# A decoder trunk on eight cores: pooling two feature chunks at a time, earlier release of convolution weights, and a new order of the v tiles

## The chip, the cores and the metric

The kernel runs on all 8 cores of one Trainium2 chip. Each core serves one prompt of 2048 tokens and 16 sample tokens, with the same weights, and the cores exchange nothing. The metric is the device time of the slowest core in microseconds, over a whole inference step of four layers.

## What is computed

Activations stand as features x tokens (8 chunks of 128 features, 2064 tokens). Layers 0 and 2 mix by pooling and by a spatial gate, layers 1 and 3 by a short convolution; each layer then cross-attends into 256 memory tokens. Cut to what matters here:

```
# layers 0, 2
z = h @ w_in; xa, ga, u, v, gb = split(z)                  # 1024 features each
pooled[:, group g] = trailing mean of xa over w_g - xa     # w = 2, 4, 8, 16; 256 features (2 chunks) a group
ya = (pooled @ pool_map[g]) * pool_scale * silu(ga)
vn = rms_norm(v, sgu_g)                                    # also an output for the sample tokens
yb = u * (tril(w_s) @ vn in chunks of 128 tokens + b_s) * silu(gb)
out = [ya, yb] @ w_out
# layers 1, 3
z = h @ w_in; bg, cg, xc, g = split(z)                     # 2048 features each
y = conv3(cg * xc); out = (bg * y * silu(g)) @ w_out
```

## The kernel before

Each engine has one program, written out by hand, and runs it in order; waits are on semaphores. `T.sig` names what an instruction signals, and `q.wait_ge(*T.at(...))` waits for it.

**Weights** come in units of 512 KB (as bf16) into 8 slots of WB. GpSimd's queue loads unit after unit (`load`, L1352); a unit waits until the one that had its slot was given back by `release`, which notes how far TensorE has come. A slot goes to the unit that stands next in the order of release. `odd_layer` takes four units per pair of feature chunks (cg, xc, bg, g) and one for the memory projection, and gives back all four after the pair's last token block.

**PSUM** has 8 banks. `next_bank` hands out banks 0 to 5 in a ring, and `open_bank` waits for what freed the bank last, which `group` (L348, one product of 8 matmuls over a token block, 5 blocks of 512, 512, 512, 256 and 272 tokens) and others write down in `free`. `next_pair` takes two banks at once.

**v tiles** (`even_layer`): 17 tiles of tokens in order, the last with the 16 sample tokens. Per tile TensorE projects (`v_proj`, L413, 32 matmuls), ScalarE takes the norm (L761 to L767), VectorE multiplies (`v_norm`, L983, and for the samples L981 before it as the output rows), TensorE mixes two tiles later (`v_mix`, L428), and VectorE adds the bias into YA (`v_bias`, L993, and L998 for the samples, eight short instructions). On VectorE the tile loop runs `v_norm(ti)`, in layer 0 some parts of h (`h_chunk`, L909), and then `v_bias(ti - 2)`. The projection frees its pair at "v normed", the mix at "v bias", so `v_proj(ti)` waits for `v_bias(ti - 4)`. After tile 16 and mixes 14 and 15 come the gate groups gb and u; the mix of tile 16 stands after the first pair of them.

**Pooling** (`pool`, groups with window 16, 8, 4, 2 in that order): TensorE makes xa for two feature chunks, then ga for two, and ScalarE copies xa into XA (f32, with 16 halo columns) and the gate into YA. VectorE sums by doubling (L1025; 4, 3, 2 or 1 dependent sums between two scratch buffers PT1 and PT2) and writes the pooled block (L1034), first for chunk 0 and then for chunk 1. TensorE's map of block b stands after the xa and ga of block b + 1 (`ya_map`), and waits for the pooled block and for a bank, which the multiply `ya` (L1068) frees. For the first block there are two short head instructions per chunk (L1032, L1039), and for the last the sample columns (L1043 to L1048).

**Convolution**: ScalarE copies cg, VectorE multiplies by xc (L1137), ScalarE applies the first tap ("conv 0"), VectorE adds two taps (L1158), and multiplies by bg (L1163) and by silu(g) (L1167). In the first step of an odd layer the scale for the norm of token block 4 (`norm_rs`) stands on ScalarE between the cg copy and conv 0.

Of the kernel before, what the change touches and what calls it, by code (L numbers as in the profile page):

```python
# [24 lines left out]
POOL_W = (2, 4, 8, 16)  # L25
NW = 8
# [72 lines left out]
def build_program():  # L99
# [27 lines left out]
    with ExitStack() as st:  # L127
# [49 lines left out]
        PT1 = SCR[:, 2112:2640]  # L177
        PT2 = SCR[:, 2640:3168]
# [20 lines left out]
        PTOK = EOb[:, 0:1024]  # L199

# [76 lines left out]
        def pe_program(pe):  # L277
# [140 lines left out]
            def v_mix(i, ti):  # L418
                m = 128 if ti < 16 else NS
                vn = VN[ti % 3][0:m, :]  # L420
# [12 lines left out]
            def even_layer(i):  # L433
# [6 lines left out]
                for ti in range(17):  # L440
                    v_proj(i, ti, w)
                    for what, pairs in SUMS.get(ti, []) if i == 0 else []:
                        for p in pairs:
                            norm_pair("mem", 0, p) if what == "mem" else norm_pair(0, what, p)
                    flush()
                    if ti >= 2:
                        v_mix(i, ti - 2)
                for u in w:
                    release(u)
                v_mix(i, 15)  # L450
                for pr in range(4):
                    wg, wu = weights(), weights()
                    for jj in range(2):
                        cc = pr * 2 + jj
                        for b in range(5):
                            group(("gb", i, cc, b), wg, jj * 128, h_block(b), b, ("gb silu", i, cc, b))
                            group(("u", i, cc, b), wu, jj * 128, h_block(b), b, ("yb", i, cc, b))
                            if cc == 0 and b == 0:
                                v_mix(i, 16)
# [33 lines left out]
            def odd_layer(i):  # L493
                for half in range(2):
                    for pr in range(4):
                        w = [weights() for _ in range(4)]
                        for jj in range(2):
                            fc = half * 8 + pr * 2 + jj
                            for b in range(5):
                                q.wait_ge(*T.at("h", 2 * i, b))  # L500
                                group(("cg", i, fc, b), w[0], jj * 128, h_block(b), b, ("cg copy", i, fc, b))
                                group(("xc", i, fc, b), w[1], jj * 128, h_block(b), b, ("cx", i, fc, b))
                                group(("bg", i, fc, b), w[2], jj * 128, h_block(b), b, ("bg mult", i, fc, b))
                                group(("g", i, fc, b), w[3], jj * 128, h_block(b), b, ("g silu", i, fc, b))
                        for u in w:
                            release(u)
# [168 lines left out]
        def act_program(act):  # L675
# [69 lines left out]
            def even_layer(i):  # L745
# [6 lines left out]
                for ti in range(17):  # L752
                    k = T.bank.get(("v", i, ti), 0)
                    m = 128 if ti < 16 else NS
                    vst = VST[0:m, ti % 2:ti % 2 + 1]
                    q.wait_ge(*T.at("v", i, ti))
                    if ti:
                        q.wait_ge(*T.at("v square", i, ti - 1))
                    if ti >= 2:
                        q.wait_ge(*T.at("v normed", i, ti - 2))  # L760
# [7 lines left out]
                    if i and ti == 0:  # L768
                        norm_rs(2 * i, 4)
                    if i == 0 and ti in SCALES:  # L770
                        norm_rs("mem", 0) if SCALES[ti] == "mem" else norm_rs(0, SCALES[ti])
                    if i == 0 and ti in SQUARES:
                        what, pairs = SQUARES[ti]
# [11 lines left out]
                for pos, g in enumerate(GROUPS):  # L785
                    for b in range(5):
# [16 lines left out]
            def odd_layer(i):  # L803
                cw0 = 120 + (i // 2) * 48
                for fc in range(16):
                    for b in range(5):
# [5 lines left out]
                        if e == 0:  # L812
                            norm_rs(2 * i, 4)
# [6 lines left out]
                        evict(YA[:, fc % 8, cols(b)], ("g", i, fc, b), PSA[:, k, 0:n], AF.Silu, ("g silu", i, fc, b))  # L820
                    if fc % 2:
# [77 lines left out]
        def dve_program(dve):  # L899
# [69 lines left out]
            def v_norm(i, ti):  # L969
                m = 128 if ti < 16 else NS  # L970
                k = T.bank.get(("v", i, ti), 0)
                vst = VST[0:m, ti % 2:ti % 2 + 1]
# [4 lines left out]
                if ti >= 3:  # L977
                    q.wait_ge(*T.at("v mix", i, ti - 3))
# [4 lines left out]
                dve.scalar_tensor_tensor(out=VN[ti % 3][0:m, :].rearrange("p (a b) -> p a b", a=2), in0=vps, scalar=vst, in1=gv,  # L983
# [18 lines left out]
            def pool(i, g, b):  # L1002
# [6 lines left out]
                for jj in range(2):  # L1009
                    cc = g * 2 + jj  # L1010
                    q.wait_ge(*T.at("xa copy", i, cc, b))
                    if jj == 0:
                        if e >= 2:
                            q.wait_ge(*T.at("map", i, GROUPS[(e - 2) // 5] * 2 + 1, (e - 2) % 5))
                        else:
                            q.wait_ge(*T.at("nsv stored", i))
                            q.wait_ge(*T.at("mem norm stored", DEPTH - 1))
                    if last_body:
                        q.wait_ge(*T.at(*last_body.pop()))
                    last_body.append(("pool body", i, cc, b))  # L1020
                    cur, sh, lo = x[:, jj, :], 1, 0
                    while sh < w:
                        nxt = PT2 if sh in (2, 8) else PT1
                        lo += sh
                        dve.tensor_tensor(out=nxt[:, lo:HALO + n], in0=cur[:, lo:HALO + n], in1=cur[:, lo - sh:HALO + n - sh],  # L1025
                                          op=ALU.add).then_inc(*T.sig("dve_done", "pool sum", i, cc, b, sh))
                        q.wait_ge(*T.at("pool sum", i, cc, b, sh))
                        cur, sh = nxt, sh * 2
                    h0 = 0
                    if b == 0:  # L1030
                        h0 = 16
                        dve.tensor_tensor(out=HD[:, jj, :], in0=cur[:, HALO:HALO + 16], in1=INVT[:, g, :], op=ALU.mult).then_inc(  # L1032
                            *T.sig("dve_done", "pool head", i, cc))
                    dve.scalar_tensor_tensor(out=POOLED[:, b % 2, jj, h0:n], in0=cur[:, HALO + h0:HALO + n], scalar=1.0 / w,  # L1034
                                             in1=x[:, jj, HALO + h0:HALO + n], op0=ALU.mult, op1=ALU.subtract).then_inc(
                        *T.sig("dve_done", "pool body", i, cc, b))
                    if b == 0:
                        q.wait_ge(*T.at("pool head", i, cc))
                        dve.tensor_tensor(out=POOLED[:, b % 2, jj, 0:16], in0=HD[:, jj, :], in1=x[:, jj, HALO:HALO + 16],  # L1039
                                          op=ALU.subtract).then_inc(*T.sig("dve_done", "pool body", i, cc, b))  # L1040
# [31 lines left out]
            def even_layer(i):  # L1072
# [3 lines left out]
                for ti in range(17):  # L1076
                    v_norm(i, ti)
                    if i == 0 and ti in CHUNKS:
                        b, c0, c1 = CHUNKS[ti]
# [5 lines left out]
                    if ti >= 2:  # L1085
                        v_bias(i, ti - 2)
# [5 lines left out]
                v_bias(i, 15)  # L1092
                v_bias(i, 16)
                for cc in range(8):
                    for b in range(5):
# [3 lines left out]
                        q.wait_ge(*T.at("v bias", i, 16))  # L1099
# [496 lines left out]
```

## Time and profile before

| | |
|---|---|
| median of 3 runs | 2845.46 us (2842.24 to 2846.49) |
| profiled execution | 2847.53 us |
| its span on the slowest core (core 1) | 2846.0 us |
| spans of the other cores | 2835.9, 2839.0, 2829.2, 2823.5, 2834.1, 2839.0, 2828.1 us |
| mean granted TensorE clock | 0.985 to 0.989 of full speed |
| busy on core 1 | TensorE 95%, VectorE 58%, ScalarE 32%, GpSimd 7% |

In the rows of the profile PE is TensorE's matmuls, DVE VectorE, ACT ScalarE and POOL GpSimd. A row of the timeline has its start and length in us, the engine, the line of the code, the tensors and shapes, and how many instructions it merges; in square brackets stands how long the engine had been idle and what ended that. Several executions of one kernel agree within some 0.2%.

### The profile page before, as it was taken

How to read it: one execution, taken by the hardware profiler on the slowest of the kernel's cores; microseconds unless marked ns; L12 is line 12 of the kernel's file. 1: busy time of each engine (PE TensorE's matmuls, PEld its weight loads, DVE VectorE, ACT ScalarE, POOL GpSimd, SP SyncE). 2: the span in 40 equal slices, each digit the busy share in tenths (PEclk: the TensorE clock that was granted, in tenths of full speed). 3: DMA queues.
4: the chain of work that ended last, by engine and by line, in shares of the span. 5: the costliest groups of instructions: out<-in, count | busy, mean ns of one | idle time of the engine just before them, and what ended most of it. 6: DMA issues, size and time to landing. Idle time of an engine off the chain costs nothing.

```text
span 2846.0 us, 47894 instructions; the slowest of 8 cores (2823.5 to 2846.0 us)
## 1 busy us (share of the span) xinstructions
PE 2701.4 (95%) x17296; PEld 1547.6 (54%) x17296; DVE 1642.6 (58%) x3223; ACT 902.1 (32%) x1848; POOL 199.0 (7%) x367
## 2 busy tenths in 40 slices
PE   5899999899999999998999998998999999999898
PEld 3655555445555555553486555554465555555444
DVE  3644775556655455564564348665665555556556
ACT  3410233454222032334442102334433212323354
POOL 0000001110000000010100000010100000000100
PEclk9999999999999999999999999999999999999999
DMA  8323246874222322297722122476613230334956
GB/s 202 61 57 54 41 74 97 140 122 76 42 42 46 67 41 42 41 113 138 119 73 53 31 34 51 85 126 117 119 44 68 56 56 16 63 61 60 140 96 165
DMA packets 84645, 222.51 MB, mean 78 GB/s; under 512 B 19296, under 2 KB 29664, under 8 KB 84224
## 3 DMA queue, kind: packets, MB, share of 16 engines
q0 software_dynamic: 50688, 181.43, 39.2%
q1 hardware_dynamic: 33728, 38.03, 5.2%
q8 instruction: 144, 2.36, 0.3%
q14 instruction: 85, 0.70, 0.1%
HBM read 381.20 MB, written 21.73 MB: 142 GB/s over the span
## 4 chain that ended last, share of the span: by engine, by line
PE 81%; DVE 7%; DMA 6%; ACT 3%; issue 3%; DVEq 0%; POOL 0%; ACTq 0%; SPq 0%; POOLq 0%
PE PSA L348 59%; PE PSA L559 7%; PE PSA L582 6%; PE PSA L413 3%; DMA SCR<-ck 3%; PE PSA L328 2%; PE PSA L400 1%; DVE H L909 1%; DVE SCR L1025 1%; DMA SCR<-cv 1%; DMA WB<-w_in_c 1%; PE PSA L568 1%; DMA XP<-x 1%; DVE NM L1201 1%; ACT SQF L705 1%
## 5 line engine op out<-in xcount | busy, mean ns | idle before, releaser
L348 PE MATMUL PSA<-H,WB 128*128 128x512 bf16 (+2 forms) x7680 | 1357.0, 339 | 14.0 <-DVE SCR L983 6.9
L348 PEld LDWEIGHTS PSA<-H,WB 128*128 128x128 bf16 x7680 | 752.8, 98 | 610.0 <-issue 22.3
L348 PE MATMUL PSA<-YA,WB 128*128 128x512 bf16 (+2 forms) x2560 | 461.9, 338 | 0.0
L922 DVE TENSOR_TENSOR XP<-PSA,XP 128x512 f32<-128x512 f32 (+2 forms) x480 | 280.3, 586 | 262.5 <-PE PSA L348 219.2
L683 ACT ACTIVATE SCR<-PSA 128x512 f32<-128x512 f32 (+5 forms) x320 | 164.6, 514 | 641.2 <-PE PSA L348 629.6
L348 PEld LDWEIGHTS PSA<-YA,WB 128*128 128x128 bf16 x2560 | 249.0, 98 | 196.6 <-issue 3.5
L683 ACT ACTIVATE YA<-PSA 128x512 bf16<-128x512 f32 (+1 forms) x304 | 159.3, 531 | 400.2 <-PE PSA L348 295.9
L1158 DVE SCALAR_TENSOR_TENSOR SCR<-SCR,GV 128x512 f32<-128x512 f32 (+1 forms) x320 | 206.1, 644 | 101.0 <-ACT SCR L683 83.9
L705 ACT ACTIVATE SQF<-XP 128x1024 bf16<-128x1024 f32 (+3 forms) x192 | 158.5, 843 | 285.9 <-DVE XP L922 217.5
L582 PE MATMUL PSA<-H,YA 128*128 128x512 bf16 (+1 forms) x1280 | 242.9, 337 | 2.8 <-ACT H L683 2.8
L559 PE MATMUL PSA<-YA,H 128*128 128x512 bf16 x1024 | 240.3, 389 | 1.2 <-DVE YA L1189 0.6
L909 DVE SCALAR_TENSOR_TENSOR H<-XP,GV,RS 128x512 bf16<-128x512 f32 (+3 forms) x344 | 195.2, 614 | 18.0 <-ACT RS L720 18.0
L1137 DVE TENSOR_TENSOR SCR<-PSA,SCR 128x512 f32<-128x512 f32 (+2 forms) x160 | 94.1, 588 | 187.5 <-PE PSA L348 186.8
L683 ACT ACTIVATE SCR<-SCR,GV 128x512 f32<-128x512 f32 (+1 forms) x160 | 101.8, 636 | 265.1 <-DVE SCR L1137 265.1
L582 PEld LDWEIGHTS PSA<-H,YA 128*128 128x128 bf16 x1280 | 120.8, 98 | 98.8 <-issue 13.0
L559 PEld LDWEIGHTS PSA<-YA,H 128*128 128x128 bf16 x1024 | 99.9, 100 | 129.4 <-issue 19.6
L843 ACT ACTIVATE KV<-PSA,NM 128x256 f32<-128x256 f32 x256 | 118.0, 476 | 134.0 <-DVE NM L1201 134.0
L1201 DVE TENSOR_REDUCE NM<-PSA 128x4 f32<-128x1024 f32 x64 | 78.4, 1224 | 139.6 <-PE PSA L559 139.6
L413 PE MATMUL PSA<-WB,H 128*128 128x256 bf16 (+1 forms) x1088 | 134.0, 284 | 26.1 <-DMA WB<-w_in_ab 11.9
L1025 DVE TENSOR_TENSOR SCR<-SCR 128x527 f32<-128x527 f32 (+5 forms) x200 | 119.5, 598 | 47.1 <-ACT SCR L683 29.4
L413 PEld LDWEIGHTS PSA<-WB,H 128*128 128x128 bf16 (+1 forms) x1088 | 108.1, 101 | 46.7 <-issue 29.8
L328 PE MATMUL PSA<-SQF,onesb 128*128 128x512 bf16 (+3 forms) x392 | 93.8, 331 | 36.3 <-ACT SQF L705 36.3
(106 smaller groups left out, 1684.8 us busy)
## 6 DMA issues: line engine op xcount, KB each, us to landing
SCR<-ck POOLq DMA_DIRECT2D x64, 512.0 KB, 17.4
SCR<-cv POOLq DMA_DIRECT2D x64, 512.0 KB, 8.9
WB<-w_in_c POOLq DMA_DIRECT2D x64, 512.0 KB, 11.3
WB<-w_in_ab POOLq DMA_DIRECT2D x40, 512.0 KB, 11.0
WB<-w_out_ab POOLq DMA_DIRECT2D x16, 512.0 KB, 9.0
WB<-w_k POOLq DMA_DIRECT2D x16, 512.0 KB, 7.3
WB<-w_v POOLq DMA_DIRECT2D x16, 512.0 KB, 9.3
WB<-w_q POOLq DMA_DIRECT2D x16, 512.0 KB, 15.9
```

The source lines that it names most:

```text
L328: mm = pe.matmul(PSA[:, 7, 0:width], lhsT=onesb[:], rhs=squares(n, b, p)[:, c, :], start=(p == 0 and c == 0), stop=(p == 3 and c == 1))
L348: mm = pe.matmul(PSA[:, k, 0:n], lhsT=wv[:, kc, c0:c0 + 128], rhs=src[:, kc], start=(kc == 0), stop=(kc == nk - 1))
L413: mm = pe.matmul(PSA[0:m, k + qd // 2, (qd % 2) * 256:(qd % 2) * 256 + 256], lhsT=H[:, kc, t0:t0 + m], rhs=wv[:, kc, :], start=(kc == 0), ...
L559: mm = pe.matmul(PSA[:, k + half, :], lhsT=H[:, kc, ti * 128:(ti + 1) * 128], rhs=WQK[:, kc, half * 512:(half + 1) * 512], start=(kc == 0) ...
L582: mm = pe.matmul(PSA[:, k, 0:width], lhsT=VWO[:, kc, fc * 128:(fc + 1) * 128], rhs=H[:, kc, t0:t0 + width], start=(kc == 0), stop=(kc == 7))
L683: act.activation(out=out, in_=src, func=func, scale=scale).then_inc(*T.sig("act_done", *done))
L705: act.activation(out=squares(n, b, p), in_=src, func=AF.Square).then_inc(*T.sig("act_done", "square", n, b, p))
L843: act.activation(out=E32[:, h * 256:(h + 1) * 256], in_=PSA[:, k + h // 2, (h % 2) * 256:(h % 2) * 256 + 256], func=AF.Exp, bias=NM[:, ti ...
L909: dve.scalar_tensor_tensor(out=out, in0=XP[:, kc, t0:t0 + width], scalar=gcol(gain_base(n) + kc), in1=RS[:, T.rs.get((n, b), 0), 0:width], ...
L922: dve.tensor_tensor(out=XP[:, fc, t0:t0 + width], in0=PSA[:, k, 0:width], in1=XP[:, fc, t0:t0 + width], op=ALU.add).then_inc(*T.sig("dve_d ...
L1025: dve.tensor_tensor(out=nxt[:, lo:HALO + n], in0=cur[:, lo:HALO + n], in1=cur[:, lo - sh:HALO + n - sh], op=ALU.add).then_inc(*T.sig("dve_ ...
L1158: dve.scalar_tensor_tensor(out=cv[:, 0:m], in0=cx[:, r:r + m], scalar=gcol(cw + 16 * r), in1=cv[:, 0:m], op0=ALU.mult, op1=ALU.add).then_i ...
```

## The change

1. Pooling takes both feature chunks of a group in one instruction: XA, PT1 and PT2 are seen as 128 x 2 x columns, and each sum, body and head instruction runs over both. It therefore waits for the copy of the second chunk. PT1 takes the place of both old scratch buffers, and PT2 moves into the first columns of YA; two waits guard it (the yb projection before the first pooling, the pooling of window 4 before the last group's gates).
2. In the convolution layers each of the four weight units is given back right after its own last group.
3. The v tiles run in the order VORDER, 0 to 13, then 16 (the samples), then 14 and 15. On VectorE the bias add stands ahead of the normalisation. After the last mix but one the ring of banks is moved on by two.
4. The norm's scale for block 4 in the odd layers moves behind the first g gate on ScalarE.

```
+VORDER = tuple(range(14)) + (16, 14, 15)
-        PT1 = SCR[:, 2112:2640]
-        PT2 = SCR[:, 2640:3168]
+        PT1 = SCR[:, 2112:3168].rearrange("p (j c) -> p j c", j=2)
+        PT2 = YAf[:, 0:2112].bitcast(F32).rearrange("p (j c) -> p j c", j=2)
...
-                for ti in range(17):
+                for o, ti in enumerate(VORDER):
                     v_proj(i, ti, w)
...
-                    if ti >= 2:
-                        v_mix(i, ti - 2)
+                    if o >= 2:
+                        v_mix(i, VORDER[o - 2])
                 for u in w:
                     release(u)
-                v_mix(i, 15)
+                v_mix(i, VORDER[15])
+                ring[0] = (ring[0] + 2) % 6
...
                                 group(("cg", i, fc, b), w[0], jj * 128, h_block(b), b, ("cg copy", i, fc, b))
+                                if jj and b == 4:
+                                    release(w[0])
                                 group(("xc", i, fc, b), w[1], jj * 128, h_block(b), b, ("cx", i, fc, b))
+                                if jj and b == 4:
+                                    release(w[1])
                                 group(("bg", i, fc, b), w[2], jj * 128, h_block(b), b, ("bg mult", i, fc, b))
+                                if jj and b == 4:
+                                    release(w[2])
                                 group(("g", i, fc, b), w[3], jj * 128, h_block(b), b, ("g silu", i, fc, b))
-                        for u in w:
-                            release(u)
+                        release(w[3])
...
+                        if pos == 3 and b == 0:
+                            q.wait_ge(*T.at("pool body", i, GROUPS[2], 4))
...
-                        if e == 0:
-                            norm_rs(2 * i, 4)
...
                         evict(YA[:, fc % 8, cols(b)], ("g", i, fc, b), PSA[:, k, 0:n], AF.Silu, ("g silu", i, fc, b))
+                        if e == 0:
+                            norm_rs(2 * i, 4)
...
-                for jj in range(2):
-                    cc = g * 2 + jj
-                    q.wait_ge(*T.at("xa copy", i, cc, b))
...
+                q.wait_ge(*T.at("xa copy", i, g * 2 + 1, b))
...
+                if e == 0:
+                    q.wait_ge(*T.at("yb out", i, 7, 4))
...
+                cur, sh, lo = x, 1, 0
+                while sh < w:
+                    nxt = PT2 if sh in (2, 8) else PT1
+                    lo += sh
+                    dve.tensor_tensor(out=nxt[:, :, lo:HALO + n], in0=cur[:, :, lo:HALO + n], in1=cur[:, :, lo - sh:HALO + n - sh],
+                                      op=ALU.add).then_inc(*T.sig("dve_done", "pool sum", i, g, b, sh))
...
+                dve.scalar_tensor_tensor(out=POOLED[:, b % 2, :, h0:n], in0=cur[:, :, HALO + h0:HALO + n], scalar=1.0 / w,
+                                         in1=x[:, :, HALO + h0:HALO + n], op0=ALU.mult, op1=ALU.subtract).then_inc(
+                    *T.sig("dve_done", "pool body", i, g, b))
...
-                for ti in range(17):
+                for o, ti in enumerate(VORDER):
+                    if o >= 2:
+                        v_bias(i, VORDER[o - 2])
                     v_norm(i, ti)
...
-                    if ti >= 2:
-                        v_bias(i, ti - 2)
...
-                        q.wait_ge(*T.at("v bias", i, 16))
+                        q.wait_ge(*T.at("v bias", i, VORDER[16]))
```

## Rows read from the trace of the kernel before

**Rows 1.** The page's busy times, with shares of the span.

```profile
PE 2701.4 (95%) x17296; PEld 1547.6 (54%) x17296; DVE 1642.6 (58%) x3223; ACT 902.1 (32%) x1848; POOL 199.0 (7%) x367
```

**Rows 2.** TensorE's waits over the span: total us, times, longest us.

```profile
PE PSA L328 <- ACT SQF L705: 36.3, 23, 8.2
PE PSA L601 <- DMA SCR<-ck: 32.8, 6, 9.4
...
PE PSA L348 <- DVE YA L1068: 10.2, 7, 4.2
PE PSA L413 <- DVE YA L993: 8.1, 12, 1.9
PE PSA L348 <- DVE SCR L983: 6.9, 2, 3.5
...
PE PSA L348 <- DMA WB<-w_in_c: 4.7, 4, 1.9
PE PSA L348 <- DVE SQF L1048: 3.4, 2, 1.7
...
PE PSA L348 <- DVE SCR L1158: 1.7, 2, 0.9
...
PE PSA L348 <- DVE SCR L1163: 0.5, 1, 0.5
```

**Rows 3.** Timeline of layer 0's first pooling group (window 16).

```profile
300.21 13.98 PE L348 MATMUL PSA<-H,WB 128*128 128x512 bf16 x64
...
311.48 3.12 DVE L1025 TENSOR_TENSOR SCR<-SCR 128x527 f32<-128x527 f32 x4 [0.17 <-ACT SCR L683]
...
314.71 0.69 DVE L1034 SCALAR_TENSOR_TENSOR SQF<-SCR 128x512 bf16<-128x512 f32 x1
...
329.60 1.41 DVE L1068 SCALAR_TENSOR_TENSOR YA<-PSA,GV,YA 128x512 bf16<-128x512 f32 x2 [0.18 <-DVE SCR L1053]
...
330.50 1.86 PE L348 MATMUL PSA<-SQF,WB 128*128 128x512 bf16 x4 [4.18 <-DVE YA L1068]
...
343.75 0.62 PE L348 MATMUL PSA<-SQF,WB 128*128 128x272 bf16 x4 [1.72 <-DVE SQF L1048]
```

**Rows 4.** Groups of instructions by form, over the span: busy us, mean ns.

```profile
L1025 DVE TENSOR_TENSOR SCR<-SCR 128x527 f32<-128x527 f32 x48 | 34.0, 707 | 30.2 <-ACT SCR L683 27.6 <-DVE SQF L1034 0.5
...
L1025 DVE TENSOR_TENSOR SCR<-SCR 128x271 f32<-128x271 f32 x32 | 14.0, 438 | 3.7 <-ACT SCR L683 1.7 <-DVE SQF L1034 0.4
```

**Rows 5.** Timeline of TensorE, first and last row of the last group.

```profile
415.95 13.98 PE L348 MATMUL PSA<-H,WB 128*128 128x512 bf16 x64
...
450.39 0.81 PE L348 MATMUL PSA<-YA,WB 128*128 128x512 bf16 x3
```

**Rows 6.** Windows of 1 us: busy of PE, PEld, DVE, ACT, POOL; clock; DMA.

```profile
328.00:329.00 1.00, 0.00 (x0) 0.00 (x0) 0.89 (x2) 0.00 (x0) 0.00 (x0) 0.71 0.00 0
...
335.00:336.00 1.00, 1.00 (x10) 0.77 (x9) 0.78 (x3) 0.21 (x1) 0.00 (x0) 0.88 0.00 0
...
61.00:62.00 1.00, 1.00 (x7) 0.72 (x5) 1.00 (x2) 0.00 (x0) 0.00 (x0) 0.50 1.08 375
```

**Rows 7.** Timeline of layer 2's last v tiles.

```profile
1512.04 3.65 PE L413 MATMUL PSA<-WB,H 128*128 128x256 bf16 x32 [0.19 <-DVE YA L993]
...
1516.07 3.66 PE L413 MATMUL PSA<-WB,H 128*16 128x256 bf16 x32
...
1521.77 1.27 DVE L981 SCALAR_TENSOR_TENSOR SQF<-PSA,VST,SCR 16x1024 f32<-16x1024 f32 x1 [1.61 <-ACT VST L767]
```

**Rows 8.** Timeline at the first gate pair, layers 2 and 0.

```profile
1524.38 6.33 PE L348 MATMUL PSA<-H,WB 128*128 128x512 bf16 x16 [3.47 <-DVE SCR L983]
...
132.31 3.61 PE L348 MATMUL PSA<-H,WB 128*128 128x512 bf16 x16 [3.46 <-DVE SCR L983]
...
136.31 1.23 DVE L998 TENSOR_SCALAR YA<-PSA,SCR 128x16 bf16<-128x16 f32 x8 [1.90 <-PE PSA L428]
```

**Rows 9.** Timeline of TensorE in layer 1, longest wait for convolution weights.

```profile
869.20 2.96 PE L348 MATMUL PSA<-H,WB 128*128 128x512 bf16 x13 [1.88 <-DMA WB<-w_in_c]
```

More of the change, by code:

```diff
@@ L439, in even_layer @@
                 w = [weights() for _ in range(4)]
-                for ti in range(17):
+                for o, ti in enumerate(VORDER):
                     v_proj(i, ti, w)
-                    for what, pairs in SUMS.get(ti, []) if i == 0 else []:
+                    for what, pairs in SUMS.get(o, []) if i == 0 else []:
                         for p in pairs:
@@ L767, in even_layer @@
                     act.activation(out=vst, in_=vst, func=AF.Exp, scale=-0.5).then_inc(*T.sig("act_done", "v rs", i, ti))
-                    if i and ti == 0:
+                    if i and o == 0:
                         norm_rs(2 * i, 4)
[L770 to L773, printed above, removed]
+                    if i == 0 and o in SCALES:
+                        norm_rs("mem", 0) if SCALES[o] == "mem" else norm_rs(0, SCALES[o])
+                    if i == 0 and o in SQUARES:
+                        what, pairs = SQUARES[o]
                         for p in pairs:
@@ L976, in v_norm @@
                 q.wait_ge(*T.at("sgu_g loaded", i))
-                if ti >= 3:
-                    q.wait_ge(*T.at("v mix", i, ti - 3))
+                if o >= 3:
+                    q.wait_ge(*T.at("v mix", i, VORDER[o - 3]))
                 if ti == 16:
@@ L1008, in pool @@
                     q.wait_ge(*T.at("pool pad", i, g))
-                for jj in range(2):
-                    cc = g * 2 + jj
-                    q.wait_ge(*T.at("xa copy", i, cc, b))
[L1012 to L1040, printed above, removed]
@@ new lines, in pool @@
+                q.wait_ge(*T.at("xa copy", i, g * 2 + 1, b))
+                if e >= 2:
+                    q.wait_ge(*T.at("map", i, GROUPS[(e - 2) // 5] * 2 + 1, (e - 2) % 5))
+                else:
+                    q.wait_ge(*T.at("nsv stored", i))
+                    q.wait_ge(*T.at("mem norm stored", DEPTH - 1))
+                if e == 0:
+                    q.wait_ge(*T.at("yb out", i, 7, 4))
+                if last_body:
+                    q.wait_ge(*T.at(*last_body.pop()))
+                last_body.append(("pool body", i, g, b))
@@ new lines, in pool @@
+                cur, sh, lo = x, 1, 0
[4 more added lines that the diff above has]
+                                      op=ALU.add).then_inc(*T.sig("dve_done", "pool sum", i, g, b, sh))
+                    q.wait_ge(*T.at("pool sum", i, g, b, sh))
+                    cur, sh = nxt, sh * 2
@@ L1041, in pool @@
+                if b == 0:
+                    q.wait_ge(*T.at("pool head", i, g))
+                    dve.tensor_tensor(out=POOLED[:, b % 2, :, 0:16], in0=HD[:], in1=x[:, :, HALO:HALO + 16],
+                                      op=ALU.subtract).then_inc(*T.sig("dve_done", "pool body", i, g, b))
                 if b == 4:
@@ L1075, in even_layer @@
                     h_all(0, 1)
-                for ti in range(17):
+                for o, ti in enumerate(VORDER):
+                    if o >= 2:
+                        v_bias(i, VORDER[o - 2])
                     v_norm(i, ti)
-                    if i == 0 and ti in CHUNKS:
-                        b, c0, c1 = CHUNKS[ti]
+                    if i == 0 and o in CHUNKS:
+                        b, c0, c1 = CHUNKS[o]
                         for kc in range(c0, c1):
@@ L1091, in even_layer @@
                                               op0=ALU.mult).then_inc(*T.sig("dve_done", "sgu diag", i))
-                v_bias(i, 15)
-                v_bias(i, 16)
+                v_bias(i, VORDER[15])
+                v_bias(i, VORDER[16])
                 for cc in range(8):
```

24 lines of the change are left out of this document (14 added, 10 removed).

## The prediction

> **What bounds the kernel now.** I read the page's totals first: TensorE is busy for 95% of the span and every other engine for at most 58% [rows 1]. So only time in which TensorE waits, or runs at the lower of its two clock levels, can be won. The list of what TensorE waited for [rows 2] is the second view. Its two largest entries, the squares ahead of the norm sums (36.3 us) and the cache transfers (32.8 us), are not touched. Touched are the entries of the pooling (L1068 and L1048, 10.2 + 3.4 us), of the v tiles (L993 and L983, 8.1 + 6.9 us) and of the convolution layers (w_in_c, 4.7 us, and two small ones). The third view is the order of time around those waits, and the fourth the granted clock in windows of 1 us, since a wait can be paid twice.
>
> **Pooling of both chunks in one instruction.** In the group with window 16, VectorE does four dependent sums and a body per chunk. The sums start at 311.48 and the body at 314.71 [rows 3], 3.23 us for four, or 0.807 us for one of some 525 elements. By form one lasts 707 ns at 527 elements and 438 ns at 271 [rows 4], so an element costs 1.05 ns and an instruction 0.807 - 0.55 = 0.26 us more, whatever its length. One instruction of 2 x 527 elements then costs 0.26 + 1.11 = 1.36 us, where a pair costs 1.61. I take that a second row costs nothing of its own: no row has this form with two rows of that length, so the bounds are 1.36 us and the 1.61 us of the pair, and the form is nearest to the single row. Group 16 has 25 pairs in a layer, so 6.4 us, and about 0.3 us for its two short head instructions: 6.7 us in all.
>
> Against it stands the new start: the first pooling waits for both copies, one matmul group later, 13.98 / 8 = 1.7 us [rows 5]. VectorE's chain over the group thus ends about 5.0 us earlier. Is VectorE what sets the end there? TensorE's stage without stalls can be read from the last group, 415.95 to 450.39 [rows 5], and with the last map's 0.5 us it is 34.9 us. The first group runs from TensorE's start at 300.21 to the map at 343.75 plus 0.5 [rows 3]: 44.0 us. VectorE has hardly a gap in it: it is the bound, by way of the map's PSUM bank that L1068 frees (4.18 us [rows 3]) and of the pooled block (1.72 us [rows 3]).
>
> I played the group through with the new costs. The pooling of block 2 ends at 326.4 instead of 329.2, the ya multiply in front of map 2 lets the bank go at 327.5 instead of 330.4, and TensorE, which is there at 326.1, waits 1.4 us instead of 4.2. Maps 3 and 4 wait 1.0 and 1.1 us. That is 3.5 us a layer, 7.1 us in two, of the 13.6 us that L1068 and L1048 now show: **6.5 us less**.
>
> The clock comes on top. The granted clock was 0.71 in 328 to 329, after TensorE had stood idle from 326.3, and 0.88 in 335 to 336 [rows 6], so it was at half, 1.2 GHz, up to about 335.2. TensorE worked again from 330.50, and 4.7 us at half speed are 2.3 us lost. I take it that a wait of 1.4 us does not bring that; the case that it does is the first rival. The same pattern stands in layer 2: **4.6 us less**. Pooling together: 11.1 us.
>
> The rule for chained operations in the Trainium skill (VectorE: DVE Perf Modes, "Rules for kernel authors" and "The DRAIN you can't avoid") speaks against fusing: after each operation stands a flush that grows with its length, so fusing would win nothing. By [rows 3, 4] the pitch is 0.10 us longer than the instruction; by the rule it would be some 0.4. By the rule the pooling's gain would be nil, which is the second rival below.
>
> The second scratch (PT2) now lies in YA. ScalarE's new wait ahead of the last group's gates is for the pooling of the group before, which the map in front of it in TensorE's queue has already waited for: nothing. The wait for the yb projection at the first pooling is covered by VectorE's own residual adds, which come first: nothing. If either cover were gone it would be one matmul group, 1.7 us.
>
> **v tiles: bias add ahead of the normalisation.** A projection takes the PSUM pair that the bias add of four tiles before frees, and that add stood behind a normalisation that waits for ScalarE. So TensorE waits every second tile: the projection at 1512.04 waited 0.19 us and more is lost in the refill; the one at 1516.07 did not and came 4.03 us later [rows 7]. In the new order the add fills the time in which VectorE waits for ScalarE. It starts about 0.6 us after the projection's end, lasts 1.2, and the normalisation can start at 2.0 (1516.07 + 3.66 to 1521.77 [rows 7]), so it isn't pushed back. Queued behind the add's wait are that normalisation and, through it, the mix after next, which has 0.7 us to spare. Of the 8.1 us I leave 1.8: in layer 0 parts of h are made right behind the normalisation and come up to 0.6 us later, and a projection waits for them. **6.3 us less.** The bounds are 8.1 and 3.
>
> **Samples' tile before the last two.** Now its two full-length instructions (1521.77 to 1524.38) stand between TensorE's last mix and the first gate group, which waits 3.47 us for the bank [rows 7, 8]. In the new order they come at place 14. Mix 13 needs the bank that they free: 2.04 + 2.6 = 4.6 us after the sample's projection, where TensorE arrives at 4.0, a tile's pitch: 0.6 us of wait. At the end the ring is moved on by a pair, so that the gate group takes the bank of the samples' bias add, eight short instructions of 1.23 us together [rows 8]. These wait for the samples' mix, and tile 14's mix covers only 0.5 us of it: 0.9 us of wait. The mix of tile 15 behind the gate pair is ready in time, and its add ends as far behind the gate pair as now (5.2 us [rows 8]), so the gates' buffers see no change. 3.47 becomes about 1.6: in two layers **3.8 us less**. The bounds are nil and 6.9.
>
> In layer 2 the clock adds to it: the 16 matmuls behind the wait took 6.33 us against 3.61 in layer 0 behind the same wait [rows 8]. **2.7 us less** if the shorter waits leave the clock alone. In layer 0 the clock did not fall after 3.46 us of idling, so idling alone does not settle it.
>
> TensorE's "clock default is throttled, activity releases it" (Trainium skill, TensorE: Matmul & The Clock Gate, "What's actually happening") agrees with [rows 6] and changes no term.
>
> **Convolution layers.** Four units are given back together after the last group. Unit w[0] is the one whose slot the fourth unit of the next pair needs; that one is waited for by the first g group (1.88 us in the longest case [rows 9]). It will be released three groups of 272 columns earlier, by [rows 5] 3 x 1.75 x 272 / 512 = 2.8 us, and its transfer starts alone. All such waits are shorter than 2.8 us. The 1.7 us put down to L1158 [rows 2] stand at the same place, where VectorE had long been done, so I count them as this transfer too. GpSimd's queue has nothing but the next loads behind. The norm's scale moved behind the g gate lets conv 0 go earlier (0.5 us, L1163 [rows 2]); h for block 4 is wanted 20 us later, so it has cover. 4.7 + 1.7 + 0.5: **6.9 us less**, bounds nil and 6.9. Not every core has these waits, but the others were up to 7 us and more ahead by the table above, so without this term they end at about the same time.
>
> **Sum.** 6.5 + 4.6 + 6.3 + 3.8 + 2.7 + 6.9 = 30.8 us. The profiled execution took 2847.5 us with a span of 2846.0, and 1.5 us lie around it. 2847.5 - 30.8 = 2816.7, and since the median of the runs is 2 us below the profiled one, I say **2816 us**. All waits for transfers of the cache start from the end of the pooling or convolution, so they move along and eat none of it.
>
> **Rivals.**
> - *The clock still falls.* At 61 us it was 0.50 [rows 6] though the wait before it was 1.9 us, the longest of L993 [rows 2], so the shorter waits here may trigger it as well. All of 4.6 + 2.7 lost: 2824 us. Chance 0.2.
> - *Merging wins nothing* (the rule above): VectorE's chain keeps its length and starts 1.7 us later in both layers. 11.1 lost and 3.4 added: 2831 us. Chance 0.1. The steady gap of 0.10 us at both lengths speaks against it.
> - *The early release doesn't do what it says*: the transfer is slowed by other cores' traffic, not by its start. 6.9 lost: 2823 us. Chance 0.08.
> - *Slower:* the merged instruction runs below one element a cycle, through its two rows or since ScalarE writes YA while VectorE uses it as scratch. Windows 16 and 8 have 90 such instructions where VectorE sets the pace. The rest of the change wins 19.7 us, so it decides from 19.7 / 90 = 0.22 us above the pair, at 1.83 us against the 1.36 I take (1.49 ns an element). At twice the element cost, 2.47 us, it is 2847.5 - 19.7 + 77 = 2905 us. Every row of this form runs at 1.05 ns. Chance 0.05.
>
> **Chances and range.** The forecast has 0.5, the rivals 0.43, and 0.07 is for what I don't see. No change that can be told (within 0.2%, 5.7 us, about what a measurement tells) gets 0.05, slower 0.06, faster 0.89. The range reaches down to 2804, all bounds at their best and the start's clock dip gone too, and up to 2834, past the case of useless merging.
>
> **What will show it.** The sums' form 128x1054 at about 1.25 us, 100 of them. TensorE's waits for L1068 and L1048 together at 7 instead of 13.6 us, and no half clock in either first pooling group. L993 below 2, and L983 gone, with about 0.9 us waits for the samples' bias add and 0.6 for the samples' normalisation in each even layer. No wait for w_in_c. I am wrong if the merged sum lasts over 1.4 us, or if the clock dips stay where the waits went.

## The result and the profile after

The changed kernel takes 2808.9 us, median of 5 runs (four from 2808.8 to 2811.5, the fifth 2883.1), where the kernel before takes 2845.5 (5 runs, 2842.2 to 2849.1). The ratio is 0.9871 with a 95% interval of 0.9859 to 0.9884, so 36.5 us less; 29.5 were predicted (2816, range 2804 to 2834). In some runs of every kernel, as in the fifth here, the cores of one die show a lower granted clock and a longer time; the ratios leave out the strongest of these runs, and the medians given beside them leave out all.

The profiled execution has its slowest core in core 2 (before, core 1). First the spans:

```profile
core 1: 2805.6 us, clock 0.990
core 2: 2809.9 us, clock 0.989
core 3: 2800.7 us, clock 0.992
```

Then TensorE's waits on core 2, which answer to [rows 2] (us in total, times, longest us). Lines have moved: L705 is L712 now, L683 is L690, L601 is L608, L1068 is L1076, L1048 is L1056, L993 is L1002, L998 is L1007, and L981 and L983 are L990 and L992.

```profile
PE PSA L329 <- ACT SQF L712: 35.9, 22, 9.4
PE PSA L608 <- DMA SCR<-ck: 33.5, 4, 10.2
...
PE PSA L414 <- DVE H L918: 8.0, 3, 6.3
...
PE PSA L349 <- DVE YA L1076: 4.6, 6, 1.5
...
PE PSA L349 <- DVE YA L1007: 1.9, 2, 0.9
...
PE PSA L429 <- DVE SCR L992: 1.2, 2, 0.6
PE PSA L349 <- ACT RS L690: 0.7, 1, 0.7
PE PSA L349 <- DVE SQF L1056: 0.5, 1, 0.5
```

The two large entries stand about as they were. Pooling's 13.6 us (L1068 and L1048) are 5.1. The wait of the last map can also be put down to ScalarE's copy: 0.7 us here, and before, in the two groups with window 8, this line of core 1:

```profile
PE PSA L348 <- ACT RS L683: 1.5, 2, 0.8
```

With these entries the pooling's waits on core 1 are 5.9 us, where they were 15.1. L993's 8.1 are gone, the gates' wait for L983 too (6.9). In their place stand the two new small waits: 0.9 us twice for the samples' bias add and 0.6 twice for their normalisation. No w_in_c is left on this core; core 1 has one of 0.6 us.

VectorE in the first pooling group of layer 0, core 1 (start, duration, operation, in brackets the idle time before it), beside [rows 3, 4]:

```profile
299.45 1.26 DVE L1033 TENSOR_TENSOR SCR<-SCR 128x1054 f32<-128x1054 f32 x1 [3.73 <-ACT SCR L690]
300.82 1.25 DVE L1033 TENSOR_TENSOR YA<-SCR 128x1050 f32<-128x1050 f32 x1
302.17 1.25 DVE L1033 TENSOR_TENSOR SCR<-YA 128x1042 f32<-128x1042 f32 x1
...
306.17 0.17 DVE L1061 COPY SCR<-SCR 128x32 f32<-128x32 f32 x1
306.52 1.26 DVE L1033 TENSOR_TENSOR SCR<-SCR 128x1054 f32<-128x1054 f32 x1 [0.17 <-DVE SCR L1061]
```

A merged sum lasts 1.25 us and the next starts 1.35 to 1.37 us after it did, the same 0.10 us behind the instruction's end as with half the length. The forecast was 1.36. The first line shows the price: VectorE idles 3.73 us until both copies are there. Before, it idled 2.00:

```profile
302.97 3.12 DVE L1025 TENSOR_TENSOR SCR<-SCR 128x527 f32<-128x527 f32 x4 [2.00 <-ACT SCR L683]
```

Counted from TensorE's start of the group (294.97 now, 300.21 before), the first sum begins after 4.48 us instead of 2.76: 1.72 us later, 1.7 were forecast. TensorE in the same group:

```profile
322.53 1.25 PE L349 MATMUL PSA<-SQF,WB 128*128 128x512 bf16 x4 [1.46 <-DVE YA L1076]
323.62 3.87 PE L349 MATMUL PSA<-H,WB 128*128 128x272 bf16 x32
328.08 0.38 PE L349 MATMUL PSA<-SQF,WB 128*128 128x256 bf16 x2 [0.59 <-DVE YA L1076]
328.74 0.38 PE L349 MATMUL PSA<-SQF,WB 128*128 128x256 bf16 x2 [0.28 <-DVE YA L1076]
...
333.48 0.62 PE L349 MATMUL PSA<-SQF,WB 128*128 128x272 bf16 x4 [0.73 <-ACT RS L690]
```

The map that waited 4.18 us waits 1.46. It takes 1.25 us where it took 1.86 [rows 3], and the 32 matmuls behind it take 3.87 where they took 5.38:

```profile
332.16 5.38 PE L348 MATMUL PSA<-H,WB 128*128 128x272 bf16 x32
```

TensorE stays at 2.4 GHz. The granted clock there (window of 1 us; busy of PE, PEld, DVE, ACT, POOL; clock; DMA), where [rows 6] had 0.71 in 328 to 329:

```profile
323.00:324.00 1.00, 0.93 (x7) 0.55 (x7) 0.90 (x3) 0.00 (x0) 0.00 (x0) 1.00 0.00 0
```

The end of the v tiles in layer 2 (core 1), beside [rows 7, 8]:

```profile
1484.31 3.66 PE L414 MATMUL PSA<-WB,H 128*128 128x256 bf16 x32
1488.57 0.61 PE L429 MATMUL PSA<-EO,SCR 128*128 128x128 bf16 x8 [0.61 <-DVE SCR L992]
1489.02 3.66 PE L414 MATMUL PSA<-WB,H 128*128 128x256 bf16 x32
1492.61 0.91 PE L429 MATMUL PSA<-EO,SCR 16*128 16x16 bf16 x16
1494.44 3.61 PE L349 MATMUL PSA<-H,WB 128*128 128x512 bf16 x16 [0.93 <-DVE YA L1007]
```

Both new waits stand where they were forecast, with 0.61 and 0.93 us for a forecast of 0.6 and 0.9, and the 16 gate matmuls take 3.61 us, not 6.33.

### The profile page after: what moved, and what is told of

Same layout as the page of the kernel before. It is cut to its first block, busy times and chain, and to the rows that moved or that the text cites. A ratio compares the mean times of both kernels' runs of the same rounds, so it can differ in the third digit from the quotient of the medians.

```text
span 2809.9 us, 47582 instructions; the slowest of 8 cores (2795.2 to 2809.9 us)
## 1 busy us (share of the span) xinstructions
PE 2689.4 (96%) x17296; PEld 1544.6 (55%) x17296; DVE 1622.3 (58%) x3067; ACT 907.8 (32%) x1852; POOL 198.4 (7%) x367
## 4 chain that ended last, share of the span: by engine, by line
PE 87%; DMA 5%; DVE 4%; ACT 2%; issue 1%; POOL 0%; SPq 0%; DVEq 0%; ACTq 0%; POOLq 0%
PE PSA L349 63%; PE PSA L566 7%; PE PSA L589 7%; PE PSA L414 4%; DMA SCR<-ck 3%; PE PSA L329 2%; PE PSA L401 2%; DMA SCR<-cv 1%; DVE H L918 1%; PE PSA L575 1%; DMA XP<-x 1%; ACT SQF L712 1%; DVE NM L1209 1%; PE PSA L608 1%; PE PSA L612 1%
## 5 line engine op out<-in xcount | busy, mean ns | idle before, releaser
L690 ACT ACTIVATE SCR<-PSA 128x512 f32<-128x512 f32 (+5 forms) x320 | 164.6, 514 | 629.7 <-PE PSA L349 614.1
L690 ACT ACTIVATE YA<-PSA 128x512 bf16<-128x512 f32 (+1 forms) x304 | 159.4, 531 | 393.9 <-PE PSA L349 288.2
L712 ACT ACTIVATE SQF<-XP 128x1024 bf16<-128x1024 f32 (+3 forms) x192 | 158.6, 843 | 286.5 <-DVE XP L931 218.1
L690 ACT ACTIVATE SCR<-SCR,GV 128x512 f32<-128x512 f32 (+1 forms) x160 | 101.9, 637 | 261.2 <-DVE SCR L1145 255.4
L1175 DVE TENSOR_TENSOR YA<-YA,SCR 128x512 bf16<-128x512 bf16 (+2 forms) x160 | 94.2, 589 | 31.1 <-DVE SCR L1171 27.7
```

Of the source, the lines that this page charges most:

```text
L690: act.activation(out=out, in_=src, func=func, scale=scale).then_inc(*T.sig("act_done", *done))
L712: act.activation(out=squares(n, b, p), in_=src, func=AF.Square).then_inc(*T.sig("act_done", "square", n, b, p))
```

## A ledger by stages

All kernels here issue the same 17,296 matmuls in the same stages, so a stage can be cut from the trace by counting them, from the start of its first matmul to that of the next stage's. The table holds such differences in us, medians over the six cores whose trace holds every matmul where no core is named; places of v tiles count from 0. The stages not listed, some 1,000 us, agree to 0.1 us, except for the start, the attention, and two stages that are 0.3 us shorter (what follows the pooling in layer 0, the first convolution pair of layer 3).

```
stage (layer 0 / layer 2)        before          after - before
gates                            113.76/114.27   -1.63/-2.15
pooling, window 16                43.98/44.00    -5.02/-5.35
pooling, window 8                 36.83/37.02    -1.69/-1.88
v tiles, places 2 to 16, core 1   77.3 /59.6     -5.0 /-3.3
place 16 to the first gate         8.31/8.31     -2.89/-2.89
convolution pairs, layer 1                       -0.7 in sum (core 1: -7.3, core 2: -5.1)
```

The gates take 112.12 us on every core now. Before, they took 112.07 in layer 0 and 114.79 in layer 2 on core 1, and up to 114.9 on the others. The v tiles of layer 0 (places 2 to 16) won 5.0 us on core 1 and 5.4 on core 5, but 2.9 to 4.1 on the others, and the trace shows why. Before, the clock fell at place 4 on cores 1 and 5: 32 matmuls took 5.32 us, where the other four cores took 3.65 behind the same wait. After, all six take 3.65. First before, then after, core 1:

```profile
58.40 5.32 PE L413 MATMUL PSA<-WB,H 128*128 128x256 bf16 x32 [1.91 <-DVE YA L993]
```

```profile
60.17 3.65 PE L414 MATMUL PSA<-WB,H 128*128 128x256 bf16 x32 [1.05 <-DVE H L918]
```

## The experiments

**One part at a time.** Four kernels, each the kernel before with one part of the change. For pooling alone the scratch and both chunks in one instruction:

```diff
-                for jj in range(2):
-                    cc = g * 2 + jj
...
+                q.wait_ge(*T.at("xa copy", i, g * 2 + 1, b))
...
+                    dve.tensor_tensor(out=nxt[:, :, lo:HALO + n], ...
```

> Only the pooling of both chunks in one instruction (with the second scratch in YA); order of the v tiles and convolution layers as before. Theory 1, the parts add up, each worth the stalls of its own stages: the two groups with window 16 fall from 44.0 to about 38.8 us and the two with window 8 from 36.9 to 35.2, the sum form lasts 1.25 us, everything else stays, 13.9 us less (ratio 0.9951). Theory 2, part of what the mixers win is given back in the cross attention, whose cache transfers don't move along: the same stages fall, but the attention of layers 0 and 2 grows by 2 to 4 us, so 10 to 12 us less. Rival, merging wins only through the clock: the clock dips go but TensorE's waits for L1068 and L1048 stay near 13 us, 4.6 us less.

For the v tiles alone the order, the ring and the early bias add:

```diff
+VORDER = tuple(range(14)) + (16, 14, 15)
...
+                    if o >= 2:
+                        v_bias(i, VORDER[o - 2])
                     v_norm(i, ti)
...
+                ring[0] = (ring[0] + 2) % 6
```

> Only the v tiles: samples' tile before the last two, bias add ahead of the normalisation, ring moved on by two. Theory 1: the v stages with the wait behind them fall from 132.3 to about 127 and from 75.3 to 69.2 us, the gates of layer 2 by 2.7 where the clock had fallen, 14.1 us less (0.9950). Theory 2: 2 to 4 us of it come back in the attention, 10 to 12 us less.

The same without the new order and the ring, so that only the bias add moves ahead of the normalisation:

> Only the bias add ahead of the normalisation; tiles in order 0 to 16, no move of the ring. Theory 1: the waits for L993 (8.1 us) go, the wait of 3.5 us for the samples' normalisation stays or grows by the bias add of tile 14, which now stands ahead of it but fills ScalarE's time (0 to 0.5 us), and the clock dip of layer 2 stays: 6 to 8 us less. Rival, the samples' place is what matters: within 2 us of before.

And the convolution's early release with the moved norm scale:

```diff
+                                if jj and b == 4:
+                                    release(w[0])
...
-                        for u in w:
-                            release(u)
+                        release(w[3])
```

> Only the convolution layers: units given back one by one, the norm's scale behind the first g gate. Theory 1: the pairs of feature chunks in layer 1 that last 58.3 to 59.6 us on some cores all last 57.6, and the first pair of each odd layer is 0.3 to 0.7 us shorter, 1 us less on a core without such waits and 7 on one with them; for the slowest core 1 to 7 us less (0.9975 to 0.9997). Rival, the transfers are slowed by other cores' traffic and not by their start: waits for w_in_c of over 1 us stay.

Measured: pooling 0.9961 (0.9925 to 0.9997), v tiles 0.9991 (0.9949 to 1.0032), bias 0.9964 (0.9923 to 1.0004), convolution 0.9968 (0.9936 to 0.9999). The intervals are too wide to tell the parts apart. By the medians, against 2845.8 us of before in the same call: pooling 2833.7 (-12.1, expected -13.9), v tiles 2830.1 (-15.7, expected -14.1), bias 2840.5 (-5.3, expected -6 to -8), convolution 2839.3 (-6.5, expected -1 to -7). Pooling, v tiles and convolution add up to 34.3 us of the 36.5.

The traces say it more sharply. With pooling alone the window 16 groups take 38.96 and 38.64 us, as in the full change, and the gates still 113.5 to 114.9 in 10 of 12 cases (six cores, two layers). With the v tiles alone the gates take 112.12 in all 12 and the pooling still 44.0. With the convolution alone the w_in_c waits are gone on all eight cores, every later pair of layers 1 and 3 takes 57.6 us, and the first pairs are 0.66 and 0.30 us shorter; the two first pooling groups of layer 2 are 0.4 us shorter each there too, for which I have no reason. So in its own stages each part wins by itself what it wins in the full change: theory 1, a ledger of stalls.

The second theory was that part of the gain is given back in the attention to transfers of the cache, 2 to 4 us with pooling or the v tiles alone. Counted from the first matmul of the scores to the first convolution group, before takes 151.0 us in layer 0 and 151.4 in layer 2 (medians of six cores, which lie up to 8 us apart). Pooling alone takes 152.1 and 150.3, the v tiles alone 152.3 and 152.7. The convolution part changes nothing ahead of layer 0's attention, and that kernel takes 152.5 there. So the parts show no growth that one could tell from scatter.

**The new order without the early bias add.** I had priced order and bias apart. This kernel has VORDER and the ring, but the bias add back behind the normalisation.

```diff
-                    if o >= 2:
-                        v_bias(i, VORDER[o - 2])
                     v_norm(i, ti)
...
+                    if o >= 2:
+                        v_bias(i, VORDER[o - 2])
                     if ti == 5:
```

> The new order of the v tiles and the moved ring on the pooling, convolution and bias code of before; the bias add stands behind the normalisation again. Theory (stalls add up): the waits of the v projections for bias adds stay near the 8.1 us of before; the gates' wait for the samples' normalisation (3.5 us twice) is replaced by about 0.9 us for the samples' bias add and 0.6 us for the samples' normalisation, and the 16 matmuls behind it in layer 2 take 3.6 us and not 6.3. Against before, by stages: v tiles with what waits behind them -1.5 to -2.5 us a layer, gates 0 or -2.7 us where the clock had fallen. Time 2845 - 6.5 = about 2839 us. Rival (order and bias only work together: without the early bias add the late tiles' adds push the pair's release back and the gate wait stays over 2 us): 2842 to 2846 us.

Ratio 1.001 (0.9989 to 1.0031): nothing won, the rival's case. TensorE's waits on core 1, and VectorE behind the last projection of layer 2:

```profile
PE PSA L414 <- DVE YA L995: 8.8, 12, 1.9
PE PSA L349 <- DVE YA L1000: 7.6, 2, 3.8
```

```profile
1512.65 1.28 DVE L985 SCALAR_TENSOR_TENSOR SCR<-PSA,VST,SCR 128x1024 bf16<-128x1024 f32 x1 [2.79 <-ACT VST L769]
1513.85 1.22 DVE L1000 TENSOR_SCALAR YA<-PSA,SCR 128x16 bf16<-128x16 f32 x8
```

The samples' bias add, for which the first gate waits, stands behind tile 15's normalisation, and that waits 2.79 us for ScalarE. The moved ring has turned one wait of 3.5 us into another of 3.8. The order is worth something only with the bias add ahead. Cut from the traces (core 1, layer 2, us):

```
                 places 2-13  places 13-16  16 to gate  16 gate matmuls
before             47.28         12.30         8.31        6.26
bias ahead alone   43.50         11.91         8.31        5.23
order, old bias    47.30         13.48         8.27        5.82
both (after)       43.51         12.79         5.42        3.45
both, no ring      43.51         12.79         7.14        5.14
```

The bias add ahead wins 4.2 us here; the new order on top of it gives 0.9 back at mix 13 and wins 2.9 at the end, and with it the clock.

**Without the ring's move.**

```diff
-                ring[0] = (ring[0] + 2) % 6
```

> The changed kernel without the one line that moves the ring on by a pair ahead of the gates. The first gate group then takes the pair of tile 15's projection, which its normalisation frees 3.3 us after the projection's end; TensorE arrives after two short mixes, 0.9 us. Theory: the gate waits 2.3 to 2.6 us instead of 0.93 in each even layer, +1.5 us a layer, and nothing else moves: 2812 us if the clock stays up, up to 2817 us if it falls in the 16 matmuls behind (2.7 us each). Rival (the ring line is worth nothing, since the bias add of the samples would be waited for anyway): 2809 us, the wait stays at 0.9.

The gate waits for the normalisation of tile 15, and in layer 2 of core 1 runs at the lower clock again:

```profile
1495.98 5.30 PE L349 MATMUL PSA<-H,WB 128*128 128x512 bf16 x16 [2.65 <-DVE SCR L991]
```

```profile
1498.00:1499.00 1.00, 1.00 (x4) 0.42 (x3) 0.00 (x0) 0.00 (x0) 0.00 (x0) 0.50 1.02 205
```

The line is worth 1.72 us a layer (7.14 against 5.42) and, where it falls, the clock behind it, as the theory had it: core 1 kept its clock in layer 0. The ratio, 0.9889 (0.9859 to 0.992), can't be told from 0.9892 (0.9865 to 0.992) of the changed kernel run again in the same call, in which before took 2855 to 2872 us; what the line is worth stands on the trace alone.

**The two waits that the change adds, and the pooling's rest.** The samples' bias add as one instruction instead of eight; the samples' second normalised copy made from the first, so that the pair comes free one instruction sooner; the halo copy behind the multiply.

```diff
-                    for cc in range(8):
-                        op = dve.tensor_scalar(out=YA[:, cc, SEQ:NT], ...
+                    op = dve.tensor_tensor(out=YA[:, :, SEQ:NT]..., in1=BS4[:, :, 0:1]... , op=ALU.add)
...
-                free[k] = free[k + 1] = ("v normed", i, ti)
+                free[k] = free[k + 1] = ("nsv", i) if ti == 16 else ("v normed", i, ti)
...
+                    dve.tensor_copy(out=VN[o % 3][0:m, :], in_=NSV)
```

> The changed kernel with three small edits more. The samples' bias add as one instruction over all eight chunks instead of eight (1.23 us): the gate's wait of 0.93 us goes, -0.9 us a layer. The samples' second normalised copy made from the first one in scratch, so that the PSUM pair comes free one instruction (1.3 us) earlier: the mix's wait of 0.61 us goes, -0.6 us a layer. The pooling's halo copy behind the multiply by the gates instead of ahead of it: -0.1 us for each of the waits that are left in windows 16 and 8, 3 to 6 of them a layer. Together -3.0 to -3.6 us: 2805.5 us against 2808.9. Rival (the saved waits only move on to the next wait, for h's chunks or for the cache): 2808 to 2809 us.

In the v tiles both waits are gone: places 13 to 16 take 12.02 us for 12.79, and 4.49 for 5.42 to the gate, of which a new wait of 0.17 us in the gates takes back 0.33. The pooling's halo copy won nothing in the groups with window 16: the first wait fell from 1.45 to 1.09 and the last one rose from 0.75 to 1.07, the rival's case in that part. The ratio, 0.9869 (0.9839 to 0.9899), does not tell this kernel from the changed one either.

The next kernel therefore hides the copy elsewhere, and starts the first sum of the first block chunk by chunk:

```diff
-                q.wait_ge(*T.at("xa copy", i, g * 2 + 1, b))
+                if e:
+                    q.wait_ge(*T.at("xa copy", i, g * 2 + 1, b))
...
+                    if sh == 1 and b < 4:
...
+                        dve.tensor_copy(out=XA[:, 1 - par, :, 0:HALO], in_=x[:, :, n:n + HALO])
                     q.wait_ge(*T.at("pool sum", i, g, b, sh))
```

> The changed kernel with the samples' bias add as one instruction and the early free pair (as in the variant before), and in the pooling two edits: the halo copy right behind the first sum of its own block, where it hides between two chained sums, in place of standing in front of the next block (0.17 us of copy and 0.18 us of wait per block in the chain that sets the pace), and the first sum of the first block made chunk by chunk, so that it starts with the first chunk and ends about 0.5 us earlier. Theory: v tiles -1.6 us a layer as measured before; the pooling's remaining waits of 1.5, 0.6, 0.3 and 0.7 us shrink by 0.5 + 3 x 0.2 = about 1.1 us, of which the last wait, which ScalarE's chain or the last block of pooling shares, gives back part: -0.6 to -1.1 us a layer. Together -4.5 to -5.5 us against the changed kernel, about 2804 us where that one takes 2809. Rival (the last wait in the group grows by what the first ones lose, as it did when the copy was put behind the multiply): -3.3 us.

The copy lies between two chained sums now (VectorE, core 1):

```profile
299.71 1.26 DVE L1045 TENSOR_TENSOR SCR<-SCR 128x1054 f32<-128x1054 f32 x1 [0.73 <-ACT SCR L690]
300.88 0.17 DVE L1051 COPY SCR<-SCR 128x32 f32<-128x32 f32 x1
301.07 1.25 DVE L1045 TENSOR_TENSOR YA<-SCR 128x1050 f32<-128x1050 f32 x1
```

The sum behind it starts 1.36 us after the one before, as without a copy between them, and no idle time follows the copy. TensorE's waits for the pooling, core 1:

```profile
PE PSA L349 <- DVE YA L1091: 2.2, 6, 0.6
PE PSA L349 <- DVE SQF L1073: 0.8, 2, 0.4
```

The window 16 groups take 37.38 us, 1.6 and 1.3 less than in the changed kernel, and those with window 8 take 34.90, 0.2 less each. With the v tiles and gates, 1.4 us a layer, the stages give 6.1 us. Three runs took 2800.2, 2801.8 and 2804.7 us, where the changed kernel in the same call took 2807.0, 2808.4 and 2808.5: 6.6 us by the medians, against 4.5 to 5.5 expected. The ratios to before, 0.9867 (0.9838 to 0.9897) and 0.9864 (0.9847 to 0.9881) for the changed kernel, don't tell the two apart; the gain rests on the stages and on three runs of each. The two edits of the pooling weren't run apart.

**The changed kernel again**, twice, as the base of those calls.

> The changed kernel again, unedited, on the same chip as its variants, as the base that they are compared with: 2809 us. Its stages in the trace should repeat to 0.1 us in v tiles, gates, pooling and convolution groups, and differ by 1 to 4 us in the attention, if that part is scatter of the cache's transfers; if the attention really gives time back, it stands again 2 to 4 us above before.

> The changed kernel unedited, as the base for the variant in the same call: stages of v tiles, gates, pooling and convolution groups as before to 0.1 us, attention within a few us of either of its two earlier profiles, with no trend against the kernel before.

On core 1 the stages of the pooling, the v tiles of layer 2, the gates and the convolution pairs repeat to 0.1 us (one pair, with the w_in_c wait of the first profile, to 0.7). The attention does not. Its medians over the cores whose other stages repeat are 153.5, 154.2 and 151.6 us in layer 0 for the three profiles (before: 151.0) and 155.1, 153.6 and 152.1 in layer 2 (before: 151.4), and the start up to the first gate varies from 122 to 129 us between these cores. So the attention varies by some 3 us for one kernel. All six of its medians lie above the one profile of before, by 0.6 to 3.6 us; whether the full change gives something back there stays open, since a single profile of before can't tell that from the scatter.

## Why the prediction was right, step by step, and where it was not

- *Merged sums, 1.36 us each.* Right, 1.35 to 1.37. The second row costs nothing of its own, and the later start costs what was said (1.72 us). The rival that merging wins nothing is refuted: the pitch is 0.10 us longer than the instruction at 527 elements and at 1054. The flush that grows with the length, in the Trainium skill (VectorE: DVE Perf Modes, "The DRAIN you can't avoid"), does not show in this form; the measurement decides. Of the 100 sums that I wanted at 1.25 us, 60 have that length; the 40 over the blocks of 256 and 272 tokens take 0.7 us.
- *Waits of the pooling, 6.5 us; clock, 4.6.* 11.1 were forecast, 13.9 came on core 1 (5.03 + 1.65 + 5.32 + 1.88). The clock's share of layer 0 is (1.86 - 1.25) + (5.38 - 3.87) = 2.1 us, forecast 2.3. Window 16's waits were forecast well (1.4, 1.0, 1.1; measured 1.46, 0.59 + 0.28, 0.73). The missed term is window 8: I played only window 16 through. Its group in layer 0 lost waits of 0.40, 0.28 and 0.76 us altogether, 1.7 and 1.9 us by stage in the two layers.
- *v tiles, 6.3 us.* Mis-sized: the bias add ahead won 4.2 us in layer 2 and 5.9 in layer 0 on core 1, 10.1 in all. Of the 5.9, 1.7 are the clock that had fallen at place 4. The sum had no term for it; only the range's lower end counted it. The rest is 4.2 us, as in layer 2. There I took the 8.1 us of the view of waits as the whole cost and left 1.8. But two tiles took 8.27 us before (1503.77 to 1512.04 on core 1) and take 7.88 now, 0.39 less, where the view shows a wait of 0.19 for the two, so the stage loses more than its idle time. The step names the pipeline's refill and doesn't price it; that it is the refill wasn't isolated. The wait for h in layer 0 grew as said where it was expected: 5.96 us became 6.35 at place 8, and 1.05 us stand at place 4, 1.4 where I left 1.8. The view's entry grew by 0.1 to 3.1 us, depending on the core, because it also holds a wait at the start that comes and goes.
- *Samples' tile, 3.8 us.* Right in size: 2.89 - 0.88 = 2.0 a layer. But it holds only together with the bias add; as a part of its own, as I priced it, it is nil or a loss.
- *Clock at the gates, 2.7 us.* Right for core 1. On the other cores the clock had fallen in layer 0 too (1.6 to 2.6 us), and the two layers together give 2.9 to 4.4 us there. Both new waits, 0.6 and 0.9, came as forecast.
- *Convolution, 6.9 us.* 7.3 on core 1, though a wait of 0.6 us for w_in_c was left there, where I wanted none. I wrote that other cores lack these waits and end at about the same time without the term. Core 2 had them too (3.9 us), and alone, the part made the slowest core 6.5 us faster.
- *"Waits for cache transfers move along and eat none of it."* Not settled, as said above: the attention's medians rose by 0.6 to 3.6 us against one profile of before and vary by some 3 us for one kernel.
- *The last step of the sum.* Taking 2 us off 2816.7, as the text says, gives 2814.7 and not the 2816 that stands there. It is nearer to the 2808.9, but changes nothing in the argument.
- *Rivals.* The clock still falls: refuted in both places. The early release does nothing: refuted. Merged sums at 1.83 us: refuted.

The sum of 30.8 was low. By the stages core 1 won 13.9 + 14.1 (v tiles and their end) + 2.6 (gates) + 7.3 = 37.9 us. The times fell by 36.5; they are those of the slowest core, which was core 1 in the profile before and core 2 after. What was missed on core 1 is 2.8 us of pooling and 4.0 of the v tiles, 1.7 of them the clock in layer 0.

## What to carry to other kernels

A stall can cost more than its entry in the view of waits, above all through the clock if it is long. Price it by the pitch of the stage with and without it. Where a ring of buffers is shifted so that a wait lands on a cheaper releaser, look at what stands ahead of that releaser in its engine's queue: order and ring are worth 2 us a layer with the bias add ahead and a loss without. When two transfers or chunks are merged, let the first instruction still run per chunk if it has to wait for both, and put short copies between links of a dependent chain rather than at its ends.

## What the hardware showed that I had not expected

The clock's fall behind one and the same wait is not certain; it differs by core and layer. I took the first 16 gate matmuls of six cores of each profile, two layers each. They take 3.5 us from start to start at 2.4 GHz, and I counted a fall where they took over 4.5. Behind waits of 3.47 us (before, pooling alone, layer 0 of the convolution alone) the clock fell in 26 of 30 cases, behind 3.65 and 3.78 us (bias ahead alone, new order without it, layer 2 of the convolution alone) in 30 of 30, behind 2.65 us (no ring move) in 8 of 12, and behind 0.93 us (after, v tiles alone) in none of 24. It costs the gates' stage 1.3 to 2.9 us each time. At place 4 of layer 0's v tiles it fell behind a wait of 1.91 us in 3 of 18 cases (before, pooling alone, convolution alone), for 1.7 us. That core 1 kept its clock in layer 0 [rows 8] was one of four exceptions among the 30, not a property of the layer. Why the clock fell in one case and not in the next stays open.
